# Part of the second layer's modulation summed on VectorE instead of TensorE

**Profiler page.** One profiled execution on the slowest core, in us unless ns is written; L12 is line 12 of the kernel. 1 busy time (PEld: TensorE's weight loads), 2 busy tenths in 40 slices (PEclk: granted clock), 3 DMA queues, 4 the chain that ended last, 5 costly groups with the idle time before them and its releaser, 6 DMA issues.

```text
span 1850.3 us, 23042 instructions
## 1 busy us (share of the span) xinstructions
PE 1571.4 (85%) x9700; PEld 815.3 (44%) x9700; DVE 492.2 (27%) x1063; ACT 395.8 (21%) x889; POOL 26.0 (1%) x49
## 2 busy tenths in 40 slices
PE   5999999999989999879788899899977676675664
PEld 1454446888644543223222355468654342232222
DVE  0124776332341011001010244865430010000002
ACT  1213676221122320000000132664221000000000
POOL 1000000000000000000000010000000000000000
PEclk8999999999999999999999899999978776668777
DMA  9435812324239999999999711035859999999995
GB/s 375 173 141 237 338 54 71 96 96 153 92 126 359 404 421 421 421 421 421 422 421 421 282 46 62 1 103 186 308 209 415 421 420 421 421 421 421 420 421 240
DMA packets 98038, 522.82 MB, mean 283 GB/s; under 512 B 10752, under 2 KB 12944, under 8 KB 42640
## 3 DMA queue, kind: packets, MB, share of 16 engines
q1 hardware_dynamic: 94384, 510.44, 68.7%
q0 software_dynamic: 3392, 10.85, 1.8%
q10 hardware_dynamic: 160, 0.06, 0.0%
HBM read 520.17 MB, written 1.15 MB: 282 GB/s over the span
## 4 chain that ended last, share of the span: by engine, by line
PE 56%; DMA 36%; DVE 6%; ACT 1%; issue 1%; POOL 0%; DVEq 0%; SPq 0%; ACTq 0%
PE psum L403 52%; DMA ring<-in_w_up 21%; DMA ring<-in_w_down 12%; PE psum L453 3%; DMA ring<-in_w_in 2%; DVE small L1472 1%; DMA ring<-in_w_ada 1%; DVE PR L1492 1%; ACT hT L1036 0%; DVE X L1587 0%; DVE X L1504 0%; DVE psum L1470 0%; DVE X L1503 0%; DVE small L1474 0%; DVE stats L1593 0%
## 5 line engine op out<-in xcount | busy, mean ns | idle before, releaser
L403 PE MATMUL psum<-ring,A 128*32 128x256 f32 (+2 forms) x4704 | 701.9, 535 | 182.4 <-DMA ring<-in_w_up 68.0
L403 PEld LDWEIGHTS psum<-ring,A 128*32 128x32 f32 (+2 forms) x4704 | 234.5, 136 | 615.3 <-issue 276.0
L403 PE MATMUL psum<-ring_r,h_hi 128*128 128x512 f32 x576 | 180.7, 396 | 5.8 <-DVE h_lo L1660 5.8
L403 PE MATMUL psum<-ring,hT 128*128 128x512 f32 (+2 forms) x512 | 171.7, 489 | 11.1 <-DMA ring<-in_w_in 5.3
L1623 DVE TENSOR_TENSOR A<-A,psum 128x512 f32<-128x512 f32 (+1 forms) x32 | 17.7, 554 | 573.6 <-PE psum L403 573.6
L403 PEld LDWEIGHTS psum<-ring_r,h_hi 128*128 128x128 f32 x576 | 110.1, 192 | 29.6 <-issue 6.6
L403 PEld LDWEIGHTS psum<-ring,hT 128*128 128x128 f32 x512 | 86.1, 194 | 83.5 <-issue 83.5
L403 PE MATMUL psum<-ring_r,h_lo 128*128 128x512 f32 x288 | 113.7, 395 | 0.0
L1255 ACT ACTIVATE A<-psum 128x512 f32<-128x512 f32 (+1 forms) x32 | 15.7, 490 | 455.7 <-PE psum L403 455.7
L1660 DVE TENSOR_TENSOR ring_r<-ring,ring_r 128x2048 fp32r<-128x2048 f32 (+2 forms) x36 | 73.8, 2053 | 94.6 <-ACT ring_r L1167 94.4
L403 PE MATMUL psum<-A 128*128 128x512 f32 (+5 forms) x240 | 93.8, 525 | 0.0
(11 more groups left out here) (173 smaller groups left out, 1212.1 us busy)
## 6 DMA issues: line engine op xcount, KB each, us to landing
ring<-in_w_gate SPq DMA_DIRECT2D x128, 1024.0 KB, 17.8
ring<-in_w_down SPq DMA_DIRECT2D x128, 1024.0 KB, 17.8
ring<-in_w_up SPq DMA_DIRECT2D x120, 1024.0 KB, 17.9
ring<-in_w_ada SPq DMA_DIRECT2D x48, 1024.0 KB, 10.2
ring<-in_w_in SPq DMA_DIRECT2D x36, 1024.0 KB, 5.0
ring<-in_w_out SPq DMA_DIRECT2D x8, 1024.0 KB, 7.0
ring<-in_w_branch SPq DMA_DIRECT2D x8, 768.0 KB, 4.4
A<-in_w_up SPq DMA_DIRECT2D x4, 1024.0 KB, 8.7
```

Source lines behind the costliest of these rows:

```text
L403: return nc.tensor.matmul(o, a, b, start=start, stop=stop, skip_group_check=True)
```

**Old kernel.**

- median of 3 runs: 1851.35 us (1849.16 to 1853.42)
- the profiled execution's own time: 1852.09 us
- its span in the trace: 1850.3 us
- TensorE, matmul: 1571.4 us, 85% of the span
- VectorE: 492.2 us, 27%
- ScalarE: 395.8 us, 21%
- HBM read: 520.17 MB
- chain that ended last: PE 56%, DMA 36%, DVE 6%

**Computes.**

```python
for l in range(2):
    # six vectors of 1024 per stream: a row of 1024 times a 1024 x 6144 matrix
    mod   = silu(c)     @ w_ada[l] + b_ada[l]
    mod_c = silu(c_ctx) @ w_ada[l] + b_ada[l]
    sh1, sc1, g1, sh2, sc2, g2 = split(mod, 6)       # the same six for the context
    h = x * (1 + sc1) + sh1
    lat, cts = project_heads(h, w_in[l], ...), project_heads(hc, w_in[l], ...)
    # attention of three branches, then the gates:
    y = (sum over branches of sigmoid(gate_logits) * (o @ w_branch)) @ w_out
    x = layer_norm(ALPHA * x + g1 * y)
    h = x * (1 + sc2) + sh2
    x = layer_norm(ALPHA * x + g2 * expert_choice_ffn(h, ...))
    # the context goes the same way in the first layer; in the second only its sh1 and sc1 are used
```

**Modification.** Of the 48 products, 20 of layer 1 are no longer done as such: all of (1, 0) and (1, 1), and the first four of (1, 2). Their pieces still go through the ring, and VectorE multiplies each by its column of the condition and adds it up, elementwise, in a 128x2048 half of X, for both streams for (1, 0) and for the latent stream alone for the others; the slot is freed by VectorE. When a third is complete, TensorE sums the accumulator over partitions with a column of ones (`ada_sum`). The pieces of (1, 0) are named during the head projections, two of (1, 1) in the attention of stream 1, and ten in the gates, two per set between the gate pieces and the branch piece. X, which is read in the projections and again after the gates, is loaded anew from the inputs under the last gate set.

```diff
@@ -115,6 +115,7 @@
         affn = sb("affn", [P, 2, 32])
         posn = sb("posn", [P, 2, 32])
         max8 = sb("max8", [32, 8])
+        sums = sb("sums", [P, 2, 32])
         psum = es.enter_context(nc.psum_tensor("psum", [P, 8, 512], F32))
         mod_all = nc.dram_tensor("mod_all", (DEPTH, 2, 48, P), F32).ap()
@@ -193,6 +194,8 @@
         mod_stored = sem("mod_stored")
         mod_cols = sem("mod_cols")
         modpair_ready = sem("modpair_ready")
+        lent_used = sem("lent_used")
+        lent_read = sem("lent_read")
         part_in = sem("part_in")
         parts = [0]
         early_in = [sem(f"early_in{i}") for i in range(4)]
@@ -310,20 +313,43 @@
-        ADA_LATER = [(0, 1), (0, 2), (1, 0), (1, 1), (1, 2)]
         ROUTE_WAITS = {"norm": (4, 5, 6), "turned": (7,), "softmax": (), "largest": ()}
         QKV_TURNS = 16
         ada_due = {}
-        for n in range(8 * len(ADA_LATER) - sum(len(ks) for ks in ROUTE_WAITS.values())):
-            at = n if n < QKV_TURNS else QKV_TURNS + (n - QKV_TURNS) * 11 // 4
-            which = ADA_LATER[n // 8]
-            ada_due.setdefault(at, {})["products"] = which + (n % 8,)
-            if n % 8 == 7:
-                ada_due.setdefault(at, {})["move"] = which
-                ada_due.setdefault(at + 2, {})["turn"] = which
-                if which[1] == 2:
-                    ada_due.setdefault(at + 4, {})["rows"] = which[0]
+        def due(at, what, which):
+            ada_due.setdefault(at, {})[what] = which
+        for n in range(QKV_TURNS):
+            due(n, "products", (0, 1 + n // 8, n % 8))
+        for third, at in ((1, 7), (2, QKV_TURNS - 1)):
+            due(at, "move", (0, third))
+            due(at + 2, "turn", (0, third))
+        due(QKV_TURNS + 3, "rows", 0)
+        for k in range(8):
+            due(3 + 3 * k // 2, "lent", (1, 0, k))
+        due(QKV_TURNS + 6, "sum", (1, 0))
+        due(QKV_TURNS + 6, "move", (1, 0))
+        due(QKV_TURNS + 8, "turn", (1, 0))
+        for k in (0, 1):
+            due(QKV_TURNS + 57 + 2 * k, "lent", (1, 1, k))
+        LENT_GATES = {0: [(1, 1, 2), (1, 1, 3)], 1: [(1, 1, 4), (1, 1, 5)], 2: [(1, 1, 6), (1, 1, 7)],
+                      3: [(1, 2, 0), (1, 2, 1)], 4: [(1, 2, 2), (1, 2, 3)]}
+        due(("gates", 3), "sum", (1, 1))
+        due(("gates", 3), "move", (1, 1))
+        due(("gates", 4), "turn", (1, 1))
+        due(("gates", 5), "sum", (1, 2))
+        lent_slot, lent_order = {}, []
+        def lent_parts(l, third):
+            if l == 1 and third == 2:
+                return {1: X[:, 0:2, :].rearrange("p t d -> p (t d)")}
+            later = {1: X[:, 2:4, :].rearrange("p t d -> p (t d)")}
+            return later if l == 1 and third else {0: X[:, 0:2, :].rearrange("p t d -> p (t d)")} | later
         for where, ks in ROUTE_WAITS.items():
             for k in ks:
@@ -401,6 +427,27 @@
             def mm(o, a, b, start=True, stop=True):
                 return nc.tensor.matmul(o, a, b, start=start, stop=stop, skip_group_check=True)
+            def ada_lent(l, third, k):
+                n = load(w_ada[l, k * P:(k + 1) * P, third * 2048:(third + 1) * 2048], 2048)
+                lent_slot[l, third, k] = (n, 16 * loads[n % RING])
+                lent_order.append((l, third, k))
+                free(n, event=(lent_used, len(lent_order)))
+            def ada_sum(l, third):
+                begin(("ada", l, third), bank=ADA_BANK)
+                pe.wait_ge(lent_used, lent_order.index(max(w for w in lent_order if w[0:2] == (l, third))) + 1)
+                parts = lent_parts(l, third)
+                for i, (s, acc) in enumerate(parts.items()):
+                    for g in range(4):
+                        ins = mm(psum[32 * g:32 * g + 32, ADA_BANK, :], sums[:, s, :], acc[:, 512 * g:512 * g + 512],
+                                 i == 0, i == len(parts) - 1 and (l, third) != (1, 2))
+                if (l, third) == (1, 2):
+                    ins.then_inc(lent_read, 1)
+                else:
+                    end(ins, ADA_BANK)
             def ada_products(l, third, k):
@@ -440,6 +487,10 @@
                     ada_rows(due["rows"])
                 if "products" in due:
                     ada_products(*due["products"])
+                if "lent" in due:
+                    ada_lent(*due["lent"])
+                if "sum" in due:
+                    ada_sum(*due["sum"])
             def ada_fill(l, where):
@@ -602,6 +653,10 @@
                             h_split[t] = split_rows(l, hT, h_hi, h_lo, t)
                     else:
                         wg = gate_pieces(n, br)
+                    if l == 0:
+                        ada_hook(("gates", sets.index((n, br))))
+                        for which in LENT_GATES.get(sets.index((n, br)), ()):
+                            ada_lent(*which)
                     wb = split_piece(l, [w_branch[l, lo_k * P:hi_k * P, n * 512:n * 512 + 512]], hi_k - lo_k, 512)
                     if (n, br) == (0, 0):
                         for t in ts:
@@ -919,6 +974,10 @@
         @block.gpsimd
         def _(pool):
             nc.gpsimd.memset(cs[:, :, :], 0.0).then_inc(zeros_set, 1)
+            nc.gpsimd.memset(sums[:, :, :], 0.0).then_inc(pool_step, 1)
+            pool.wait_ge(pool_step, 1)
+            for s in (0, 1):
+                nc.gpsimd.memset(sums[:, s, s:s + 1], 1.0).then_inc(pool_step, 1)
             nc.gpsimd.memset(eps[:, 0:1], LN_EPS).then_inc(zeros_set, 1)
             nc.gpsimd.memset(eps[:, 1:2], RMS_EPS).then_inc(zeros_set, 1)
             pool.dma_start(X[:, 0:2, :], ctx_in.rearrange("b (t p) d -> p (b t) d", p=P)).then_inc(context_in, 16)
@@ -977,6 +1036,11 @@
                 filled(pool, ("T", l, 1, 31))
                 pool.wait_ge(mod_stored, 16 * (l + 1))
                 norm_par(l, False)
+                if l == 0:
+                    pool.wait_ge(lent_read, 1)
+                    pool.dma_start(X[:, 0:2, :], ctx_in.rearrange("b (t p) d -> p (b t) d", p=P)).then_inc(context_in, 16)
+                    pool.dma_start(X[:, 2:4, :], x.rearrange("b (t p) d -> p (b t) d", p=P)).then_inc(x_in, 16)
                 pool.wait_ge(x_ready, 2 * first_tile(l) + len(tiles(l)))
                 norm_par(l, True)
@@ -1183,7 +1247,10 @@
                 drained(act, ("O", l, 1, 7))
-                for (before, after), (n, br) in zip(split_order(l), [(n, br) for n in (0, 1) for br in range(3)]):
+                for at, ((before, after), (n, br)) in enumerate(
+                        zip(split_order(l), [(n, br) for n in (0, 1) for br in range(3)])):
+                    if l == 0:
+                        ada_hook(("gates", at))
                     for i in before:
                         high(l, i)
                     for t in tiles(l):
@@ -1299,10 +1366,33 @@
                     run(V_.tensor_scalar(dst[:, :, at:at + 8], dst[:, :, at:at + 8], 1.0, None, ALU.add))
                 mark(mod_cols)
+            def ada_lent(l, third, k):
+                n, count = lent_slot[l, third, k]
+                dve.wait_ge(slot_filled[n % RING], count)
+                done = lent_order.index((l, third, k)) + 1
+                w = part(ring[:, n % RING, :], 0, 2048)
+                if k == 0 and (l, third) == (1, 0):
+                    for t in range(4):
+                        filled(dve, ("hT", 0, t, 1))
+                elif k == 0:
+                    filled(dve, ("ada", 1, 0))
+                else:
+                    dve.wait_ge(lent_used, done - 1)
+                for s, acc in lent_parts(l, third).items():
+                    if k == 0:
+                        ins = V_.tensor_scalar(acc, w, cs[:, k, s:s + 1], None, ALU.mult)
+                    else:
+                        ins = V_.scalar_tensor_tensor(acc, w, cs[:, k, s:s + 1], acc, ALU.mult, ALU.add)
+                ins.then_inc(lent_used, 1)
             def ada_hook(step):
                 due = ada_due.get(step, {})
                 if "turn" in due:
                     ada_columns(*due["turn"])
+                if "lent" in due:
+                    ada_lent(*due["lent"])
             def modulated(name, l, t, scale, shift):
@@ -1506,6 +1596,9 @@
             def project(l, i):
                     t = tiles(l)[i]
+                    if l == 0 and i == 0:
+                        dve.wait_ge(context_in, 32)
+                        dve.wait_ge(x_in, 32)
                     if i == 0:
                         dve.wait_ge(norm_par_in, 160 * l + 64)
                     lt = ln_t[:, i % 2, :]
@@ -1661,9 +1754,20 @@
                 for i in range(EARLY_SPLITS):
                     low(i)
-                for (before, after), (n, br) in zip(split_order(l), [(n, br) for n in (0, 1) for br in range(3)]):
+                for at, ((before, after), (n, br)) in enumerate(
+                        zip(split_order(l), [(n, br) for n in (0, 1) for br in range(3)])):
+                    def lend():
```

(8 more changed lines are left out.)

**Effect.** The edit cost 2.4% of the run time.

| | before | after |
|---|---|---|
| median | 1852.34 us (4 runs) | 1896.8 us (4 runs, 1893.72 to 1897.98) |
| span of the profiled execution | 1850.3 us | 1895.8 us |
| TensorE, matmul busy | 1571.4 us | 1576.8 us |
| VectorE busy | 492.2 us | 550.8 us |
| ScalarE busy | 395.8 us | 394.3 us |

The ratio is 1.024, with a 95% interval of 1.0222 to 1.0259: 44.5 us slower.

A forecast was written before the change was run, and what follows sets the result against it. The prediction took TensorE to bound the kernel where the change acts, with VectorE close behind in the attention. Its terms, -7 + 8 + 20 = +21 us, gave 1872 us, range 1853 to 1890.

The forecast's parts named there:

- The way that it named to the other side: Gates and projections: pieces land in time and prefetch stays, so attention's 15 us come through, ending at 1838 us; faster 0.10.
- Attention, -7 us: First layer's attention: with products removed from TensorE but VectorE following closely, about 7 us net were estimated to come through.
- Gates, five stalls of 3.4 to 4.8 us, about 20 us: First layer's gates: ScalarE casts a late piece before draining, so TensorE stalls 3.4 to 4.8 us in each of five sets.
- Projections, +8 us: Head projections: chunks claim 8 or 9 of 8 slots, so weights load late, 5.0 us three times, partly covered; 8 us lost.
- VectorE has room: Head projections: VectorE can take 16 pieces' worth of added passes over 128x2048, about 2.05 us each.
- X's reload fits: End of the gates: loading X anew fits under the last gate set; no time was added for it.
- the sum of +21: Whole kernel: attention -7, projections +8 and gates +20 us give +21 us; slower 0.83.

**Why the prediction had the sign and the stages right and the size half.**

**The outcome.** The change made the kernel 44.5 us slower (1852.34 to 1896.8 us, ratio 1.024). The main cause is how the twenty pieces sit among the others in the 8-slot ring, in two places. The gates took 32.6 us longer, 209.8 instead of 177.2, nearly all of it by this: a set of weight pieces now claims 8 slots, so the next set's second gate piece can be loaded only when this set's gate products have ended; ScalarE, which waits for that piece before it goes on (9.15 us in the first set), takes it ahead of the sigmoids that drain this set's banks, and TensorE waits for the drain. With that cast, and VectorE's split of the same piece, put behind the sigmoids and drains, and nothing else changed, the kernel took 1867.8 us instead of 1896.8 and the gates 180.2 us. In the projections the change cost 16.9 us: a chunk (the work on one set of weight columns) claims 8 or 9 slots of a ring of 8, and its weights were issued only when the chunk before had ended. With the eight early pieces not loaded and VectorE's passes kept, the kernel took 1879.3 us and the projections ended at 172.7 us instead of 188.9. That run takes away 8 MB of traffic with the slots; that the slots matter is read from the trace of the change, where the DMA engines stood idle for 3.4 us ahead of a late issue. With both edits the kernel took 1850.5 us, level with the kernel before to within 0.2%. The two runs without the early pieces leave out a part of the sum, so they test the cause and are not kernels to use; the one with the cast moved alone is complete, and still slower than the kernel before.

**The forecast was 1872 us, 1853 to 1890; the measured time lies above the range.** Point by point:

- *Attention, -7 us.* It was -5.9. TensorE's work there fell by 15 us, but VectorE needs 0.98 us for a unit of stream 0 where it does not wait, as the prediction read from its timeline, so most of the removed products had only filled time that VectorE set anyway. The reason holds; that the size came so near is partly luck, as the prediction gives no working for it. The way that it named to the other side, 1838 us if both stalls stayed away, let all 15 us of the attention count: with both stalls gone the stage gained 5.9 us again, and the kernel took 1850.5 us.
- *Gates, five stalls of 3.4 to 4.8 us, about 20 us.* The stalls were there, five of them, released by ScalarE's sigmoids, 21.3 us in all, the longest 4.9 us. The mechanism and the size of the waits were right, the latter partly by luck: 5.0 us of load, 1.72 us of cast and 0.5 us of sigmoid are 7.2 us, which makes stalls of 3.0 to 4.4 us and not 3.4 to 4.8. The cast of this piece takes 1.90 us (1.72 is a mean over three shapes) and the sigmoid 0.60 us, and the first stall also holds a table load of 1.28 us that the forecast left out. What failed is the step from the stall to the stage: the prediction added only the waiting, 20 us, where the stage lost 32.6. Behind each wait several matmuls started 0.43 us apart (1.28 us for three) instead of 0.23 (0.68 for three), at 1.2 instead of TensorE's 2.4 GHz, and the granted clock read 0.92 to 0.96 over the stretches behind the stalls, where the kernel before showed 1.00 from 320 us on. With the waits filled by unused matmuls the clock stayed at 1.00 behind them, and the kernel took 1888.1 us; from the end of the first set's gate products on, the gates took 8.7 us less, 0.5 of it in the stalls, so the slow matmuls had cost 8.2 us (the whole stage took 7.3 us less, as its first set happened to run 1.4 us slower). About 2 us more are two of the three sums over partitions, 1.0 us for the eight matmuls of each: they lie in the gates, where the prediction had set them against the gain in the attention.
- *Projections, +8 us.* The cause was right, the size was half: it was +16.9. In 75 us to the end of the stage TensorE's idle time rose from 1.2 to 10.6 us (97.0 us with 95.8 busy before, 113.8 us with 103.2 busy after), near the term. The other 7.4 us are matmuls that took longer, again behind the waits: a clock of 0.81, 0.86 and 0.83 in the stretches that follow the three late loads, 1.00 before. No run filled these waits, so here the price of the clock is read from the trace alone.
- *VectorE has room.* It had: cutting its passes from 2.35 us to 0.23 us left the kernel at 1895.8 us. The price per pass was put at 2.05 us, from a neighbouring operation; 2.35 us did no harm either.
- *X's reload fits.* X, whose space the accumulators had taken, is loaded again under the last gate set. It delays nothing: from the first transpose behind the gates to the first matmul behind the routing it is 84.5 us before, 84.7 us after and 84.6 us with both edits. What follows, experts and second layer, took some 2 us longer in both traces than before (1.9 us over all behind the gates in the change, 2.5 with both edits), forecast as nothing. Its cause is open, and the runs of the kernel before alone spread from 1848.4 to 1856.3 us.

So the step that failed is one price, used twice: a wait of TensorE was priced at its length. The slow matmuls behind the waits, 8.2 us in the gates and 7.4 us in the projections, are 16 of the 24 us by which the traced change (45.5 us) exceeds the sum of +21; the rest is in small parts, waits 2.7 us longer than forecast, the sums in the gates, the later stages and the attention. The Trainium skill tells of this on the page "TensorE: Matmul & The Clock Gate", section "HAM oscillation — how this bites in real kernels": waits between bursts of matmuls bring the clock down, and the next burst starts slow. These traces agree: the five waits in the gates and two in the projections, 3.3 to 4.9 us each, were followed by matmuls at half rate, and so were two waits of 2.28 and 1.50 us with 1.35 us of work between them; with the gate waits filled until at most 1.9 us were left idle the clock stayed at 1.00.

**What to carry to other kernels.**

Before a piece is put into a ring, count the slots between it and the pieces around it: the load that matters is the one that lies a whole ring behind, and here it moved from a slot freed half a set earlier to one freed just then. On an engine that works through its program in order, let what another engine waits for (a drain) go ahead of what waits for a late load. And price a TensorE wait of several us at more than its length: here 21.3 us of waiting cost about 30.

**What was not expected of the hardware.**

- The granted clock fell in waits of 3.3 to 4.9 us each, and also around two waits of 2.28 and 1.50 us close together (0.50 in the 2.5 us behind them). The slow matmuls cost 8.2 us in the gates, for 21.3 us of waits, and 7.4 us in the projections, for 9.4 us more idle time than before. In the gate waits that unused matmuls had filled, with 0.3 to 1.9 us left idle, they cost nothing of the kind.
- On VectorE the plain multiply by a column's scalar over 128x2048 float32 took 1.28 us, the multiply-and-add with a second tensor 2.35 us: the accumulating form costs nearly twice the plain one.
